# Sample value products placed between the matmuls of the last input group, and one root taken ahead of the output projection

**Trace summary.** How to read it: one execution, slowest core, us unless ns; L and a number is a source line. 1 busy time by engine, 2 the same in 40 slices (tenths; PEclk the granted TensorE clock), 3 DMA queues, 4 the chain that set the end, 5 groups by cost and what they waited for, 6 DMA issues and landing times.

```text
span 1286.4 us, 17186 instructions
## 1 busy us (share of the span) xinstructions
PE 1271.8 (99%) x6843; PEld 1117.2 (87%) x6843; DVE 731.1 (57%) x1238; ACT 506.5 (39%) x950; POOL 102.8 (8%) x148
## 2 busy tenths in 40 slices
PE   8999999999999999999999999999999999999997
PEld 7999989999999998888888888888888888888886
DVE  6488842222222226646976666666554466886976
ACT  7355634111111133534543333333334334344653
POOL 4002682000000000100000000000000000000110
PEclk9999999999999999999999999999999999999999
DMA  8211011111101116422142424242477743234552
GB/s 274 92 34 34 18 34 39 38 45 49 50 33 50 50 33 196 147 91 74 58 180 101 170 99 171 98 173 100 169 266 259 241 119 82 82 115 144 167 180 107
DMA packets 42096, 143.50 MB, mean 112 GB/s; under 512 B 5250, under 2 KB 5330, under 8 KB 39946
## 3 DMA queue, kind: packets, MB, share of 16 engines
q1 hardware_dynamic: 37632, 127.48, 29.0%
q0 software_dynamic: 4240, 14.66, 3.8%
q10 hardware_dynamic: 146, 0.27, 0.1%
HBM read 103.74 MB, written 39.75 MB: 112 GB/s over the span
## 4 chain that ended last, share of the span: by engine, by line
PE 94%; DVE 3%; ACT 2%; issue 1%; DMA 0%; DVEq 0%; ACTq 0%
PE ps L1733 11%; PE ps L1734 11%; PE ps L1735 11%; PE ps L2214 8%; PE ps L2213 8%; PE ps L2215 8%; PE ps L2088 7%; PE ps L2090 7%; PE ps L2089 7%; PE ps L1983 7%; PE ps L2070 2%; PE ps L1754 2%; PE ps L2222 1%; PE ps L2221 1%; DVE pr L1267 1%
## 5 line engine op out<-in xcount | busy, mean ns | idle before, releaser
L1733 PE MATMUL ps<-xn,wr 128*128 128x384 f32 (+2 forms) x624 | 209.5, 336 | 0.0
L1734 PE MATMUL ps<-xn,wr 128*128 128x384 f32 (+2 forms) x624 | 207.1, 332 | 0.0
L1735 PE MATMUL ps<-xn,wr 128*128 128x384 f32 (+2 forms) x624 | 207.0, 332 | 0.0
L2214 PE MATMUL ps<-op 128*128 128x512 f32 x448 | 176.1, 393 | 0.0
L2215 PE MATMUL ps<-op 128*128 128x512 f32 x448 | 175.4, 392 | 0.0
L2213 PE MATMUL ps<-op 128*128 128x512 f32 x448 | 175.4, 391 | 0.0
L1556 DVE TENSOR_TENSOR op<-opf,op 128x512 fp32r<-128x512 f32 x112 | 81.1, 724 | 103.1 <-ACT op L1047 103.0
L1040 ACT ACTIVATE op<-opf 128x512 fp32r<-128x512 f32 x112 | 70.7, 631 | 165.9 <-DMA opf<-hidden_operands 165.9
L1145 DVE TENSOR_TENSOR wr<-raw,wr 128x1024 fp32r<-128x1024 f32 x36 | 44.5, 1236 | 139.3 <-ACT wr L710 139.2
L1733 PEld LDWEIGHTS ps<-xn,wr 128*128 128x128 f32 x624 | 118.3, 190 | 1.7
L1734 PEld LDWEIGHTS ps<-xn,wr 128*128 128x128 f32 x624 | 118.3, 190 | 1.3
(11 more groups left out here) (342 smaller groups left out, 2510.9 us busy)
## 6 DMA issues: line engine op xcount, KB each, us to landing
raw<-in_weights SPq DMA_DIRECT2D x74, 512.0 KB, 3.7
hidden_operands<-fo SPq DMA_DIRECT2D x16, 1792.0 KB, 5.9
opf<-hidden_operands SPq DMA_DIRECT2D x112, 256.0 KB, 2.7
wb<-in_weights SPq DMA_DIRECT2D x32, 512.0 KB, 4.7
xrow<-in_x_prompt SPq DMA_DIRECT2D x8, 512.0 KB, 8.4
xr<-in_x_prompt POOLq DMA_DIRECT2D x8, 512.0 KB, 5.5
residual_rows<-h POOLq DMA_DIRECT2D x8, 512.0 KB, 3.0
hb<-residual_rows SPq DMA_DIRECT2D x8, 512.0 KB, 3.6
```

The source lines that it names most:

```text
L1733: pe.matmul(out, wh, rh, start=(i == 0), stop=False)
L1734: pe.matmul(out, wh, rl, start=False, stop=False)
L1735: mm = pe.matmul(out, wl, rh, start=False, stop=(i == last))
L2214: pe.matmul(out, x[:, 0, rows_], x[:, 3, :], start=False, stop=False)
```

**Timings so far.**

| what | value |
|---|---|
| time, median of 3 | 1288.1 us (1286.96 to 1290.12) |
| profiled execution | 1288.15 us, span 1286.4 us |
| TensorE busy | 1271.8 us, 99% of the span |
| VectorE, ScalarE, GpSimd busy | 57%, 39%, 8% |
| mean granted TensorE clock | 0.997 |
| chain that ended last | TensorE 94%, VectorE 3%, ScalarE 2%, issue 1% |

**Computes.**

```python
u = rms_norm(x, g_pre) @ w_in + b_in              # q, k, v, pooling input, two gates
q, k, v, up, ga, gp = split(u)
o = window_attention(q, k, v, bias, sinks)        # sample rows: softmax over 128 cached + 8 new keys, times values
z = pool_mix(up)                                  # multi-scale causal pooling
m = sigmoid(ga) * (o @ w_attn_up) + sigmoid(gp) * (z @ w_pool_up)
h = x + rms_norm(m @ w_out, g_post_mix)           # the output projection and its root
y = h + rms_norm(square(relu(rms_norm(h, g_pre_mlp) @ w_mlp_up)) @ w_mlp_down, g_post_mlp)
```

**Modification.** For the samples' unit, the value products no longer run as one train. They stand inside the last input group: for each of its 8 terms, the high x high matmul, two products with cached values, the high x low matmul, two products with new values, and the low x high matmul. The group no longer stands behind the loop. ScalarE, ahead of the first row tile of the output projection, takes a root of a one-element column, and waits for it.

```diff
             act.wait_ge(state_out, 16 * 2)
+            act.activation(junk[:, 0:1], eps, ACT.Sqrt).then_inc(roots_on, 1)
+            act.wait_ge(roots_on, 1)
             product_root(0)
             product_root(1)
             h_root(0)
...
                     pe.wait_ge(late_in, 16 * 3)
+                    n, c = filler(FILL - 1)
+                    need(n)
+                    bank_free(g_in(n, c))
+                    out = ps[:, bank_of(g_in(n, c)), 0:CH[c][1]]
                     for b in range(NB_DEC):
-                        part, cols = slice(32 * (b % 4), 32 * (b % 4) + 32), slice(32 * b, 32 * b + 32)
-                        for g in range(KVH):
-                            pe.matmul(ps[g * HD:(g + 1) * HD, 6, cols], vcache[:, b, g * HD:(g + 1) * HD],
-                                      pt[:, 2 * (2 * g + b // 4), part], start=True, stop=False)
-                        for g in range(KVH):
-                            mm = pe.matmul(ps[g * HD:(g + 1) * HD, 6, cols], vnew[:, b, g * HD:(g + 1) * HD],
-                                           pt[0:T_DEC, 2 * (2 * g + b // 4) + 1, part], start=False, stop=True)
+                        (wh, wl), (rh, rl) = wtile(n, b), rows(xn, b, c)
+                        pe.matmul(out, wh, rh, start=b == 0, stop=False)
+                        old_values(b, 0)
+                        old_values(b, 1)
+                        pe.matmul(out, wh, rl, start=False, stop=False)
+                        new_values(b, 0)
+                        mm = new_values(b, 1)
+                        dense = pe.matmul(out, wl, rh, start=False, stop=b == KD - 1)
+                    dense.then_inc(done, 1)
                 mm.then_inc(pv, 1)
+
+            def sample_place(b, g):
+
+                return ps[g * HD:(g + 1) * HD, 6, 32 * b:32 * b + 32], slice(32 * (b % 4), 32 * (b % 4) + 32)
+
+            def old_values(b, g):
+
+                out, part = sample_place(b, g)
+                pe.matmul(out, vcache[:, b, g * HD:(g + 1) * HD], pt[:, 2 * (2 * g + b // 4), part], start=True, stop=False)
+
+            def new_values(b, g):
+
+                out, part = sample_place(b, g)
+                return pe.matmul(out, vnew[:, b, g * HD:(g + 1) * HD], pt[0:T_DEC, 2 * (2 * g + b // 4) + 1, part], start=False, stop=True)
...
-            filler_group(FILL - 1)
```

More of the change, by code:

```diff
@@ L292, in build @@
         e_sq, e_sd, e_free, es_p, es_c, es_l = (sem("e_" + n) for n in ("sq", "sd", "free", "sample_p", "sample_c", "sample_l"))
-        xs_r = sem("samples_ready")
+        xs_r, roots_on = sem("samples_ready"), sem("roots_on")
         h_r, n_sq, n_sd, n_rs, n_r = (sem(n) for n in ("h_ready", "n_sq", "n_sd", "n_rs", "n_ready"))
```

**Estimate beforehand.** TensorE's own sequence was taken as the bound (busy 99% of the span). Net 0.9 us at the value products plus 0.35 at the output projection, about 1.2 of 1288.1 us, gave 1286.9 us, range 1285.2 to 1288.7.

**Effect.** About level: a run takes 0.38% more time than it did.

The changed kernel takes 1293.18 us (median of 8, 1291.43 to 1295.1) against 1287.47 us for the kernel before (median of 8, 1286.26 to 1290.12): ratio 1.0038, 95% interval 1.0028 to 1.0047 (the two medians by themselves divide to 1.0044). It is 5.7 us slower. The time lies above the range that was given (1285.2 to 1288.7) and close to the other way that the prediction named (1293.6).

The account below looks back on a forecast made before the run.

Parts of the forecast that it names:

- the other way that the prediction named: Value products: mixed stretch counts as low work, half clock for all 7.3 us, ending about 1293.6 us; chance of slower 0.04.
- the root: Output projection: ScalarE's 1.28 us table load moves into earlier idle time, and TensorE gains about 0.35 us.
- the size of a pair of changes: Last input group: about 16 returns from small to wide matmuls cost 30 ns net per pair, 0.5 us.
- the clock: Last input group: spreading small records among wide matmuls keeps full clock, regaining about 1.4 us over about 12 matmuls.

Follow-up runs that it names:

- the root alone: The kernel before with only the early root added, value products still one train ahead of the last group: 1287.86 us against 1288.68, ratio 0.9992.
- the four runs: The changed kernel with its matmuls reordered to 6 wide, then 16 small, four times over: 1286.24 us against 1288.11, ratio 0.9983.
- the mixed order with 128 columns: The changed kernel with each of the 64 small records taking 128 columns in place of 32: 1291.18 us against 1288.68, ratio 1.0022.
- one train of 128 columns: The kernel before plus the early root, each small record of the train taking 128 columns in place of 32: 1291.07 us against 1288.11, ratio 1.0021.

**Why the prediction was wrong.**

**The main cause.** The small value products (64 records of 32 columns, weights 64 columns wide) ran before as one train, all in a row, ahead of the 24 wide matmuls of the last input group (320 columns, weights of 128 x 128). The changed kernel puts them between the wide ones, four records at a time, and is slower for two reasons: TensorE goes from wide to small and back 16 times where it did so once, and its clock is at half through most of the longer stretch. In the profiled executions the first costs 2.9 us net and the second 4.0 us, together 6.9 us, and by the same instructions in both traces 6.93 us are lost between the group ahead of the value products and the transposes of the pooling rows. The early root gives 0.47 us back. With the same 88 matmul records in another order (6 wide, 16 small, four times over) the stretch took 7.98 us at full clock and the kernel 1286.24 us, ratio to before 0.9983 (0.9974 to 0.9993). So mixing as such does not make it slower: four pairs of changes cost 0.7 us, sixteen cost 3.2 us, and in the order with sixteen the clock fell as well.

**The sum, as the traces give it.** Work without changes at full clock is 24 x 0.147 + 64 x 0.059 = 7.3 us. The changed order at full clock takes 8 x 1.32 = 10.5 us, so its changes cost 3.2 us. Measured it took 14.64 us (183.21 to 197.85), and nine gate matmuls behind it were slow for 1.28 us more (2.84 us in place of 9 x 0.173): the clock cost 4.1 + 1.3 = 5.4 us. The kernel before took 8.91 us (183.10 to 192.01) for the same work: 1.4 us to the clock and 0.2 us to the one return to wide matmuls, at half clock; its one change to small, 0.1 us, lies ahead of that window. The differences are 3.2 - 0.3 = 2.9 us and 5.4 - 1.4 = 4.0 us.

**Right: what bounds, and the root.** The prediction put the bound on TensorE's own sequence, and the root's table load on a wait of 0.44 us of which TensorE would gain 0.35. The wait is gone in the trace, and the lag between the kernels shrinks by 0.47 us between the pooling transposes and the sample rows' folding. In the three traces of other kernels with the early root that were compared in the same way (the root alone, the four runs, the mixed order with 128 columns) it shrinks by 0.48, 0.48 and 0.49 us. By time alone the gain isn't proved: with the root alone the kernel took 1287.86 us against 1288.68, ratio 0.9992 (0.9983 to 1.0002).

**Wrong: the size of a pair of changes.** The prediction took 30 ns net for each pair, on the thought that the return to wide matmuls exposes a load while the entry into the small run hides one; no row stood behind the figure. A pair measured 0.2 us, nearly seven times as much, so 3.2 us in place of 0.5, and the thought was wrong in sign for the entry: the small weights' load did not run during the wide matmul, the loader stood idle for 0.16 to 0.22 us and started together with its matmul, and both sides of the run cost about 0.1 us. The trace of the kernel before had the price: at the start of its train the distance from the last wide matmul to the first small one was 0.27 us (182.83 to 183.10) where wide ones stand 0.17 us apart, and the first wide matmul behind a run of transposes took 0.26 us (178.76 to 179.02) in place of 0.17. The lines at the start of that train, before the change:

```profile
182.66 0.34 PE L1734 MATMUL ps<-xn,wr 128*128 128x384 f32 x1
182.83 0.34 PE L1735 MATMUL ps<-xn,wr 128*128 128x384 f32 x1
183.10 0.31 PE L1911 MATMUL ps<-pt,vcache 128*64 128x32 f32 x4
183.34 0.30 PE L1914 MATMUL ps<-pt,vnew 8*64 8x32 f32 x4
```

Two times 0.1 us on 16 pairs is 3.2 us, more than the 1.4 us that a full clock could have given back.

**Wrong: the clock.** The prediction said that spreading the small records would make the low-work stretch disappear and the clock stay full, a gain of 1.4 us. The stretch at half clock grew fourfold instead. The granted clock went to 0.50 inside the mixed stretch, about 3.7 us behind its start, and was back only at about 200.5 us, some 13.6 us at half in place of about 3.3 us. The mean granted clock shows it in every execution: 0.993 or 0.995 in all eight of the changed kernel, 0.996 or 0.997 in all 38 of the kernel before that were timed beside the experiments. The prediction named this as the strongest way to be wrong, with 1293.6 us, and gave 0.04 to it; it reckoned the stretch at 7.3 us. The measured 1293.18 us is near, by luck, for the sum is another: the stretch was 3.2 us longer at full clock, and the half clock took part of it and of the gates, not all.

**What makes the changes cost.** Not the number format: with 16 pairs again and small products of full 128-column weights, full fp32 and the rounded format of the wide matmuls gave the same term, 1.65 and 1.64 us, with the same distances. Shape is part of it: where the small weights have the same 128 rows and 128 columns as the wide ones, the load ran ahead and the entry cost nothing (0.15 us from wide to small); with 64 columns the entry took 0.24 us, and with 8 rows the loader again stood idle. A change of shape among small weights costs nothing that shows: in the train of the kernel before, weights of 128 and of 8 rows alternate every four records, and four take 0.24 or 0.23 us all along. The Trainium skill, "TensorE: Matmul & The Clock Gate", Step-by-step: what each phase is for, says that the engine pulls weight loads ahead of running matmuls on certain conditions of row groups and of the background buffer. The traces agree for weights of one shape (0.17 us ahead between wide matmuls) and show it absent at these changes. Why the return to wide stays at 0.26 us in every order was not taken apart; the small matmuls ahead of it are short (59 ns from one to the next), which leaves little to hide a load behind, but that was only argued, and behind transposes (0.11 us apart) and behind the small records with full-width weights (0.09 and 0.14 us apart) it took 0.26 us too.

**What stays open.** What keeps the clock up was not settled, so the 4.0 us of the clock are measured and their cause is not shown. In 16 pairs of changes the clock fell with 32 columns, and stayed at half for 20 us when the weights were also widened to 128 columns; with 128 columns in each small record and 64-column weights it held. In one train it fell with 32 columns and with 128; in four runs with 32 columns it held. So neither the columns of the small records nor the number of changes decides alone. The same train in two executions was at half clock for about 3.3 us and 6.8 us, so a single execution's clock has a spread of its own. The mean granted clock of every timed execution agrees with the traces in the main: 0.995 to 0.998 with one train, 0.994 to 0.996 with one train of 128 columns, 0.998 or 0.999 in four runs.

**What to carry to other kernels.**

Before small matmuls are put between large ones, read from the trace what one change between them costs on each side (here 0.1 us in and 0.1 us out, visible before the change at the start of the train and behind a run of transposes), and multiply by the number of changes; few long runs are better than many short ones (runs of 0.9 us of each kind cost 0.7 us in all here). The clock pays or fails with the whole stretch: a spread that lengthens a thin stretch can hold the half clock longer than a short train did, so price the half clock over the whole new stretch and give it a real chance. A first use of a new ScalarE table belongs in idle time ahead of the chain that needs it, and its worth is the wait behind it (0.4 to 0.5 us here), not the load (1.28 us).

**What the runs showed that was not expected.**

The train with 128 columns in each record took 92 ns a record, though records of 128 columns in the other units come every 54 ns, and 32 columns took 59 ns. And small products with 128 weight columns took 0.36 us for four records (0.56 us with 8 rows) where 64 columns took 0.24 us. So the pace of small records went with the shape of their weights and not only with the columns that they stream; why was not taken apart.
